# Later modulation blocks: row-block sums on VectorE, one product of ones per vector, half-block transfers

## The diff under test

The weights come as 40 half blocks of 4 x 128 rows (1 MB) into places in turn: three for the first 18, five for the next twelve, then two. VectorE multiplies each row block by its condition value, one value per partition, and adds it to a running sum of 128 x 512, one sum per vector: eight operations per half of 128 x 512 each for the first twelve blocks (both vectors), four for the last eight (the second layer's parts that need only `c`). TensorE then sums each vector's 128 rows with one product of ones, 32 rows wide, two products per block; for the last eight blocks both read the same sum. ScalarE's copy, the eight products per block and the 0/1 sum go. Halves 0 to 17 follow the sums of squares of the 18 groups on VectorE, halves 18 to 39 stand inside `normalise_heads`. TensorE's sums are placed after given groups: seven in qkv, five in gu, eight in gv. The first gv group now waits for twelve rows instead of twenty; the bias is read for 64 rows.

```diff
-        LATE0, LATE_B, LATE = 12, 11, 20
+        LATE, LATE_ONE = 20, 12
...
-        QKV_LATE = [1, 2, 4, 5, 7, 8, 10, 11, 13, 14, 16, 17]
-        def late_at(n):
-            w = rc[:, RD:RD + KT * COLS]
-            piece = [rc[:, RD + (KT + i) * COLS:RD + (KT + i + 1) * COLS] for i in range(4)]
-            return w.rearrange("p (k n) -> p k n", k=KT), piece[0], piece[1][0:2, :], piece[2 + n % 2][0:2, :]
+        LATE_SLOT = [*(h % 3 for h in range(18)), *((h - 18) % 5 for h in range(18, 30)), *(3 + h % 2 for h in range(30, 40))]
+        LATE_STORE = {**{2 * k + 6: (k,) for k in range(7)}, 24: (7,), 26: (8,), 28: (9,), 31: (10, 11), 35: (12,),
+                      37: (13,), 39: range(14, LATE)}
+        late_slots = [*(rc[:, RD + 2048 * i:RD + 2048 * (i + 1)].rearrange("p (k n) -> p k n", k=4) for i in range(3)),
+                      *(ra[:, 2048 * i:2048 * (i + 1)].rearrange("p (k n) -> p k n", k=4) for i in range(2))]
+        late_sums = [rc[:, 2 * RD:2 * RD + COLS], rc[:, 2 * RD + COLS:2 * RD + 2 * COLS],
+                     kvt[:, AT * COLS:AT * COLS + COLS], kvt[:, AT * COLS + COLS:AT * COLS + 2 * COLS]]
+        def late_users(h):
+            return [i for i in range(h) if LATE_SLOT[i] == LATE_SLOT[h]]
+        def late_rows(k):
+            r = slice(64 * (k % 2), 64 * (k % 2) + 64)
+            return ra[r, 5120:5120 + COLS], ra[r, 5120 + COLS:5120 + 2 * COLS]
+        def late_psum(k, v=None):
+            r = 64 * (k % 2)
+            b = bank(k % 2 if k < 7 or k >= 12 else 6 + k % 2)
+            return b[r:r + 64, :] if v is None else b[r + 32 * v:r + 32 * v + 32, :]
...
-            def late_load(k):
+            def late_load(h):
+                l, block = late_source(h // 2)
+                users = late_users(h)
+                if users:
+                    pool.wait_ge(*s_late_acc.at(0, users[-1] + 1))
+                elif h > 2:
+                    pool.wait_ge(*s_qkv_red.at(0, 3 * AT))
+                load(late_slots[LATE_SLOT[h]], cols(t["ada_w"][l], 0)(block)[:, 4 * (h % 2):4 * (h % 2) + 4, :],
+                     s_late_in[LATE_SLOT[h]])
+            def late_bias(k):
                 l, block = late_source(k)
-                w, _, _, bias = late_at(k)
-                if k:
-                    pool.wait_ge(*s_late_ps.at(0, k))
-                load(w, cols(t["ada_w"][l], 0)(block), s_late_in)
-                if k >= 2:
-                    pool.wait_ge(*s_late_row.at(0, k - 1))
-                load(bias, t["ada_b"][l:l + 1, block * COLS:(block + 1) * COLS].to_broadcast([2, COLS]), s_late_in)
+                load(late_rows(k)[1], t["ada_b"][l:l + 1, block * COLS:(block + 1) * COLS].to_broadcast([64, COLS]),
+                     s_late_bias[k % 2])
             def late_store(k):
                 l, block = late_source(k)
                 pool.wait_ge(*s_late_row.at(0, k + 1))
-                load(mods[l, :, block * COLS:(block + 1) * COLS], late_at(k)[2], s_late_out)
+                load(mods[l, :, block * COLS:(block + 1) * COLS], late_rows(k)[0][0:64:32, :], s_late_out)
+                if k + 2 < LATE:
+                    late_bias(k + 2)
...
-                    late_load(0)
-                    for k in range(1, LATE):
-                        late_load(k)
-                        late_store(k - 1)
-                    late_store(LATE - 1)
+                    for h in range(2 * LATE):
+                        late_load(h)
+                        if h < 2:
+                            late_bias(h)
+                        for k in LATE_STORE.get(h, ()):
+                            late_store(k)
...
-            def late_stage(k):
-                act.wait_ge(*s_late_ps.at(0, k + 1))
-                if k:
-                    act.wait_ge(*s_late_sum.at(0, k))
-                fn(late_at(k)[1], bank(0 if k < LATE_B else 6)).then_inc(s_late_st.sem, 1)
...
-                drain(s_gu_ps, l, s_gu_sb, lambda j, v, a, m: u_cm[:, j, a:a + m], 0, ACT.Gelu_apprx_tanh,
-                      (lambda j: late_stage(LATE0 + j)) if l == 0 else None)
+                drain(s_gu_ps, l, s_gu_sb, lambda j, v, a, m: u_cm[:, j, a:a + m], 0, ACT.Gelu_apprx_tanh)
                 if l == 0:
-                    act.wait_ge(*s_late_out.at(0, 16 * LATE))
+                    act.wait_ge(*s_late_acc.at(0, 30))
...
-            def late_part(k):
-                w, _, _, _ = late_at(k)
-                pe.wait_ge(*s_late_in.at(0, 32 * (k + 1)))
-                if k == LATE_B:
-                    pe.wait_ge(*s_qkv_sb.at(0, 16))
-                if k:
-                    pe.wait_ge(*s_late_st.at(0, k))
-                ada_block(bank(0 if k < LATE_B else 6), w).then_inc(s_late_ps.sem, 1)
             def late_sum(k):
-                pe.wait_ge(*s_late_st.at(0, k + 1))
-                if k:
-                    pe.wait_ge(*s_late_row.at(0, k))
-                pe.matmul(bank(1 if k < LATE_B else 7)[0:2, :], sel[:, :], late_at(k)[1],
-                          start=True, stop=True).then_inc(s_late_sum.sem, 1)
-            def late(k):
-                if k:
-                    late_sum(k - 1)
-                late_part(k)
+                last = 2 * k + 2
+                pe.wait_ge(*s_late_acc.at(0, last))
+                if k >= 2:
+                    pe.wait_ge(*s_late_row.at(0, k - 1))
+                if k == 12:
+                    pe.wait_ge(*s_gu_sb.at(0, KT - 1))
+                for v in range(2):
+                    rows = late_sums[2 * (k % 2) + v if k < LATE_ONE else k % 4]
+                    i = pe.matmul(late_psum(k, v), ones[:, 0:32], rows, start=True, stop=True)
+                i.then_inc(s_late_sum.sem, 1)
...
                 def qkv_late(g):
-                    if l == 0 and g in QKV_LATE:
-                        late(QKV_LATE.index(g))
+                    if l == 0 and g % 2 and 3 <= g <= 15:
+                        late_sum((g - 3) // 2)
+                def gu_late(j):
+                    if l == 0 and j in (0, 1, 3, 4, 6):
+                        late_sum(7 + (0, 1, 3, 4, 6).index(j))
+                def gv_late(g):
+                    if l == 0 and g in (0, 1, 2, 3, 4, 5, 7, 9):
+                        late_sum(12 + (0, 1, 2, 3, 4, 5, 7, 9).index(g))
                 for b in range(2):
                     token_major(s_qkv_ps, l, s_qkv_sb, b * n, n, ht, [s_cols_ready.at(l, 1)] if b == 0 else (),
                                 after=qkv_late)
                 token_major(s_qkv_ps, l, s_qkv_sb, 2 * n, AT, ht, (), after=qkv_late)
                 if l == 0:
-                    pe.wait_ge(*s_late_st.at(0, LATE_B))
-                    pe.wait_ge(*s_late_row.at(0, LATE_B))
-                channel_major(s_gu_ps, l, s_gu_sb, 2, 0, ht, l, [s_vec_sb.at(0, 1)] if l else (),
-                              after=(lambda j: late(LATE0 + j)) if l == 0 else None)
+                    pe.wait_ge(*s_late_row.at(0, 7))
+                channel_major(s_gu_ps, l, s_gu_sb, 2, 0, ht, l, [s_vec_sb.at(0, 1)] if l else (), after=gu_late)
+                for c in range(2):
+                    before = [s_qkv_sb.at(l, 2 * n + AT)] + ([s_late_row.at(0, 12)] if l == 0 else [])
+                    token_major(s_gv_ps, l, s_gv_sb, c * n, n, ht, () if c else before, after=gv_late)
                 if l == 0:
-                    late_sum(LATE - 1)
-                for c in range(2):
-                    before = [s_qkv_sb.at(l, 2 * n + AT)] + ([s_late_row.at(0, LATE)] if l == 0 else [])
-                    token_major(s_gv_ps, l, s_gv_sb, c * n, n, ht, () if c else before)
+                    pe.wait_ge(*s_late_row.at(0, LATE))
...
+            LATE_ROW = {2: 7, 4: 8, 6: 9, 8: 10, 9: 11, 11: 12, 12: 13, 13: 14, 14: 15, 15: 16, 16: 17, 17: 18}
+            def late_term(h, k, v, total):
+                w, c_ = late_slots[LATE_SLOT[h]][:, k, :], ccol[:, 4 * (h % 2) + k, v:v + 1]
+                if h % 2 == 0 and k == 0:
+                    return ts(total, w, c_, None, ALU.mult)
+                return stt(total, w, c_, total, op0=ALU.mult, op1=ALU.add)
+            def late_begin(h):
+                dve.wait_ge(*s_late_in[LATE_SLOT[h]].at(0, 16 * (len(late_users(h)) + 1)))
+                if h % 2:
+                    ch.meet()
+                    dve.wait_ge(*s_late_acc.at(0, h))
+            def late_half(h):
+                late_begin(h)
+                if h >= 4 and h % 2 == 0:
+                    dve.wait_ge(*s_late_sum.at(0, h // 2 - 1))
+                for k in range(4):
+                    for v in range(2):
+                        if k:
+                            ch.meet(back=1)
+                        last = late_term(h, k, v, late_sums[2 * (h // 2 % 2) + v])
+                        if (k, v) == (3, 1):
+                            last.then_inc(s_late_acc.sem, 1)
+                        else:
+                            ch.note(last)
+            def late_whole(b):
```

(43 more changed lines are left out.)

## What the kernel has to compute

```python
mod = (jax.nn.silu(c) @ ada_w[l] + ada_b[l])[:, None, :]
sh1, sc1, g1, sh2, sc2, g2 = jnp.split(mod, 6, axis=-1)
modc = jax.nn.silu(c_ctx) @ ada_w[l] + ada_b[l]
...
h = modulate(rms_norm(x, mix_pre_g[l]), sh1, sc1)
p = h @ w_in[l]                      # q, k, v, gu, gv, convolution, gates
q = apply_rope(q_heads(p, q_norm_g[l]), cos, sin)
k, v = kv_heads(p[..., K_OFF:GU_OFF], k_norm_g[l])
...
gu = jax.nn.gelu(p[..., GU_OFF:GV_OFF])
gv = rms_norm(jax.nn.gelu(p[..., GV_OFF:CG_OFF]), gmlp_norm_g)
...
x = x + g1 * rms_norm(y, mix_post_g[l])
h2 = modulate(rms_norm(x, ffn_pre_g[l]), sh2, sc2)
x = x + g2 * rms_norm(sq_relu_mlp(h2, w_ff1[l], w_ff2[l]), ffn_post_g[l])
```

## Baseline

| | |
|---|---|
| time, median of 3 | 4161.02 us (4155.6 to 4162.97) |
| profiled execution | 4161.34 us, span 4159.5 us |
| TensorE matmul busy, whole span | 3963.8 us (95%) |
| VectorE busy, whole span | 2078.0 us (50%) |
| share of the chain that ended last | TensorE 87%, VectorE 6%, ScalarE 3%, DMA 2% |

### Profiler output for the unedited kernel

One profiled execution on the slowest core, in us unless ns is written; L12 is line 12 of the kernel. 1 busy time (PEld: TensorE's weight loads), 2 busy tenths in 40 slices (PEclk: granted clock), 3 DMA queues, 4 the chain that ended last, 5 costly groups with the idle time before them and its releaser, 6 DMA issues.

```text
span 4159.5 us, 35490 instructions
## 1 busy us (share of the span) xinstructions
PE 3963.8 (95%) x13234; PEld 2213.6 (53%) x13234; DVE 2078.0 (50%) x3807; ACT 880.0 (21%) x1755; POOL 383.0 (9%) x234
## 2 busy tenths in 40 slices
PE   6999889999999999998999899999999899899999
PEld 3344555555554545554445444446666457756665
DVE  1130440599411555557134239814566546745666
ACT  2110530000121311112215200123111333432111
POOL 1110000055111000000000003520000001000000
PEclk8999999999999999999999999999999999999999
DMA  6552001111111111111120021222222211102222
GB/s 218 195 193 79 21 6 41 61 41 61 41 61 56 56 61 61 61 61 64 41 81 20 26 81 68 74 96 76 89 94 81 69 61 49 43 21 81 81 81 81
DMA packets 125112, 294.49 MB, mean 71 GB/s; under 512 B 5307, under 2 KB 13547, under 8 KB 124961
## 3 DMA queue, kind: packets, MB, share of 16 engines
q1 hardware_dynamic: 107920, 236.58, 16.2%
q0 software_dynamic: 17040, 55.81, 4.0%
HBM read 290.20 MB, written 2.18 MB: 70 GB/s over the span
## 4 chain that ended last, share of the span: by engine, by line
PE 87%; DVE 6%; ACT 3%; DMA 2%; issue 1%; POOL 0%; DVEq 0%; SPq 0%
PE psum L358 31%; PE psum L2167 31%; PE psum L2226 12%; PE psum L2161 3%; PE psum L1037 2%; PE psum L2271 2%; PE psum L2254 1%; DMA sb_rc<-in_ada_b 1%; ACT sb_rc L1923 1%; PE psum L2212 1%; DMA sb_ring<-in_ada_w 1%; PE psum L1138 1%; ACT sb_rb L1923 1%; PE psum L2255 1%; PE psum L1158 0%
## 5 line engine op out<-in xcount | busy, mean ns | idle before, releaser
L2167 PE MATMUL psum<-sb_ht,sb_ring 128*128 128x512 f32 (+1 forms) x2448 | 892.8, 526 | 0.0
L2167 PEld LDWEIGHTS psum<-sb_ht,sb_ring 128*128 128x128 f32 x2448 | 463.7, 190 | 423.6 <-issue 404.2
L2539 DVE SCALAR_TENSOR_TENSOR sb_rc<-sb_rc,sb_vec x960 | 475.6, 575 | 0.0
L358 PE MATMUL psum<-sb_ring,sb_rc 128*128 128x512 f32 x868 | 393.5, 595 | 7.5 <-DVE sb_rc L504 7.5
L1923 ACT ACTIVATE sb_rc<-psum 128x512 f32<-128x512 f32 (+3 forms) x331 | 167.3, 526 | 1094.7 <-DVE sb_ra L520 309.5
L2226 PE MATMUL psum<-sb_ring,sb_ht 128*128 128x512 f32 x832 | 366.9, 602 | 5.4 <-DVE sb_rc L2597 3.7
L1923 ACT ACTIVATE sb_kvt<-psum 128x512 f32<-128x512 f32 (+4 forms) x214 | 108.4, 532 | 935.9 <-PE psum L2167 761.6
L358 PE MATMUL psum<-sb_ht,sb_ring 128*128 128x256 f32 (+1 forms) x1152 | 305.6, 415 | 0.0
L2167 PE MATMUL psum<-sb_rc,sb_ring 128*128 128x512 f32 (+1 forms) x768 | 276.6, 522 | 4.4 <-ACT sb_rc L1923 2.5
L358 PEld LDWEIGHTS psum<-sb_ring,sb_rc 128*128 128x128 f32 x868 | 165.0, 191 | 217.2 <-issue 204.8
L2226 PEld LDWEIGHTS psum<-sb_ring,sb_ht 128*128 128x128 f32 x832 | 159.1, 193 | 211.9 <-issue 209.9
(11 more groups left out here) (364 smaller groups left out, 4435.5 us busy)
## 6 DMA issues: line engine op xcount, KB each, us to landing
sb_ring<-in_w_in SPq DMA_DIRECT2D x37, 2048.0 KB, 8.0
sb_ring<-in_w_ff SPq DMA_DIRECT2D x32, 2048.0 KB, 8.1
sb_rc<-in_ada_w POOLq DMA_DIRECT2D x20, 2048.0 KB, 8.3
sb_ring<-in_w_ffn SPq DMA_DIRECT2D x16, 2048.0 KB, 7.9
sb_ring<-in_ada_w SPq DMA_DIRECT2D x4, 2048.0 KB, 12.6
sb_ring<-in_w_gmlp_o SPq DMA_DIRECT2D x4, 2048.0 KB, 8.1
sb_ring<-in_w_attn_o SPq DMA_DIRECT2D x4, 2048.0 KB, 8.0
sb_ring<-in_w_conv_o SPq DMA_DIRECT2D x4, 2048.0 KB, 8.3
```

Of the source, the lines that this page charges most:

```text
L358: last = pe.matmul(bank(to, width), left[k], right[k], start=k == 0, stop=k == depth - 1)
L2167: last = pe.matmul(bank(b + v, m), ring[:, slot, k, j * P:(j + 1) * P], rhs[:, k, a:a + m], start=k == 0, stop=k == KT - 1)
L2539: step = stt(conv_slot(j, a, m), conv_slot(j + 1, a + k, m), vec[:, j, k:k + 1], conv_slot(j, a, m), op0=ALU.mult, op1=ALU.add)
```

## Timing with the edit

The kernel now needs 1.1% less time.

The changed kernel takes 4113.2 us (median; 4112.89 to 4119.53) against 4161.83 us for the kernel before (median of four): a ratio of 0.989, 95% interval 0.9873 to 0.9907. The profiled spans are 4111.1 us and 4159.5 us, 48.4 us apart.

What follows compares the result with a forecast made beforehand. The prediction took TensorE to bound qkv, gu and gv: replacing some 66 us of late modulation with 18 to 35 us of products of ones saves 31 to 48 us, with a few us of stalls, giving 4122 us (4107 to 4143 us).

Steps and rivals of the forecast that it cites:

- TensorE bounds the three stretches, and VectorE's new work fits beside it: In qkv, gu and gv: TensorE sets the time; VectorE's added 180 us and its 62 us fit the 313 to 330 us left.
- 0.70 us was the estimate: VectorE's 256 new operations of 512 columns: 0.70 us each, estimated from 0.575 us at 399 columns, some 180 us.
- Some 66 us of the stretches are the late modulation: Of 362 us in qkv, gu and gv, some 66 us are late blocks of at most 1.92 us, small sums and waits.
- the 15.8 us: At the end of gu: TensorE stands for most of 15.8 us until the last row is stored, the longest wait.
- The two products of ones take 0.9 us side by side, 1.75 us if not: TensorE's products left per late block: 0.9 us if the column groups run side by side, else 1.75 us; 18 to 35 us for twenty.
- A few us of stalls: Allowance of a few us for stalls, with VectorE nearly keeping TensorE's pace in qkv.
- the row which gv waits for comes about when gu ends: In gu: VectorE's work lets the row that gv waits for come about when gu ends.
- The 85.7 us of gv are products: In gv: weight products alone need 85.7 us of TensorE, part of 295.5 us for the three stretches.
- The other side: sums of 1.1 us each would make VectorE the pace: Running sums of 1.1 us or more: qkv, gu, gv follow VectorE at some 375 us, kernel about 4175 us; slower, chance 0.06.

## Afterwards

### Why the prediction was right, and which of its steps missed

The main cause: TensorE bounds qkv, gu and gv, and the change cut what the twenty late blocks take of it from 2.77 us to 0.98 us each, 36 us of the 48.6 us gained (4161.83 to 4113.2 us). With the products of ones issued three times in turn, 2.70 us a block, and all else as changed, the kernel took 4150.2 us, beside 4162.7 us for the kernel before: the gain of TensorE's time was gone, and 12.5 us remained. By the traces those are the waits (11.2 us before, 1.0 us after) and 2 us of slow clock at the start of gv; no run put them back alone. The gain needs the order too: with gv again waiting for all twenty rows the kernel took 4166.9 us, as slow as before, and TensorE waited 46.6 us for rows while VectorE finished its sums.

Point by point:

- *TensorE bounds the three stretches, and VectorE's new work fits beside it.* Right, with little room to spare. With three quarters of VectorE's sums left out the three stretches took 314.1 us against 313.7 us. VectorE was busy 230 us; some 242 us were forecast, and 5.6 us per qkv group where 6.6 us were. But in the 125 us between the first product of ones in gu and the last row that TensorE waited for in gv, VectorE was busy 115 us. An operation took 0.67 us where two vectors alternate (eight in 5.39 us) and about 0.78 us where each waits for the one before; 0.70 us was the estimate. That the estimate came close owes something to luck. It was drawn from a group of running multiply-adds with a mean of 0.575 us, read as 399 columns wide. By the kernel's code the group mixes the convolutions of both layers, 480 operations of 399 columns and 480 of 256. Taken apart by layer (shortest, median and longest in ns, then first and last start):

```profile
L2539 DVE SCALAR_TENSOR_TENSOR sb_rc<-sb_rc,sb_vec x480: 615/626/2184, 777.3 to 1070.1; - x160
L2539 DVE SCALAR_TENSOR_TENSOR sb_rc<-sb_rc,sb_vec x480: 468/476/1487, 2460.5 to 2674.1; - x160
```

A line through the two medians gives 0.745 us at 512 columns, and the records of the new operation have medians of 0.745 to 0.752 us. Two of them overlap a little where the vectors alternate, which gives the 0.67 us.
- *Some 66 us of the stretches are the late modulation.* Right in the whole, wrong in its parts. The forecast took the stretches less their products (its terms add up to 295.4 us, not 295.5). It read the 15.8 us between 324.74 us and the first gv product in the chain of waits as TensorE standing idle. The timeline of the kernel before shows TensorE there (start, length, line, what it waited for):

```profile
321.78 10.59 PE L2167 MATMUL psum<-sb_ht,sb_ring 128*128 128x512 f32 x32
...
335.77 1.02 PE L2198 MATMUL psum<-sb_rc,sb_sel 128*2 128x512 f32 x2 [0.74 <-ACT sb_rc L1923]
340.54 3.75 PE L2226 MATMUL psum<-sb_ring,sb_ht 128*128 128x512 f32 x4 [3.75 <-DVE sb_rc L2597]
```

TensorE multiplied gu until 332.4 us, then the last block and its sums, and waited 4.5 us in all. The longer wait was for the last row to be made, not stored; that row stood behind the store of the row before. The chain had gone over to VectorE at 324.74 us, and its piece of 8.7 us called "issue" was VectorE's idle time ahead of a row. All waits of TensorE in the three stretches come to 11.2 us, and 55.5 us were its work on the blocks, 2.77 us each.

- *The two products of ones take 0.9 us side by side, 1.75 us if not.* 0.98 us: side by side. The forecast gave 18 to 35 us for twenty blocks; its 4122 us answers to about the middle, 26 us, and 19.6 us were measured. This is most of the 9 us between 4122 us and the 4113 us measured. The Trainium skill, in "TensorEngine Tiling (Array Packing)", section "Key Properties", says that tiles of the array run matmuls independently and in parallel; the trace agrees, with four instructions in 0.98 us where one after another they would take 4 x 0.44 = 1.75 us.
- *A few us of stalls.* 1.0 us. The forecast that the row which gv waits for comes about when gu ends was close: TensorE waited 0.7 us for it.
- *The 85.7 us of gv are products.* 2.1 us too many: the granted clock was 0.50 for 4.5 us after the wait ahead of gv, and 0.83 in the next 5 us. The Trainium skill, in "TensorE: Matmul & The Clock Gate", Part 1, says that the array's clock has a slow and a fast level, 1.2 and 2.4 GHz, and that recent activity decides between them. The trace agrees, 0.50 after a wait of 3.75 us and 1.00 again among the products that followed; the change took this cost away with the wait.
- *The other side: sums of 1.1 us each would make VectorE the pace.* The operations took 0.67 to 0.78 us, so this did not come. The sum behind it does not come out either: the change's 256 operations at 1.1 us and VectorE's 62 us of before are 344 us, and the 375 us that the forecast gave the three stretches would need 1.22 us each. Still, the last blocks were near it: with 64 operations more there, 50 us of VectorE, the kernel took 4157.2 us, and TensorE waited 35 us for rows.

### What to carry to other kernels

Where one engine bounds a stretch, count its own time per unit of work and its own waits, engine by engine; a gap in the chain of waits can belong to another engine while the bound one still works. Work moved to an engine with idle time pays one for one only if the gates behind it are placed so that its later finish is not waited for: the same move with the old gate gained nothing. An engine's busy share says little of how late its last result may come.

### What the runs showed of the hardware that was not expected

The order of small products matters. Twelve instructions of 32 columns of the array and 512 elements took 3.58 us when six of one vector came first and then six of the other, and 2.70 us when the vectors alternated; the kernel as a whole differed by 15 us (4165.6 and 4150.2 us). In the trace of the longer run, in the block at 196.4 us, the instructions run one at a time for the first and the last 0.9 us and two at a time in between; where the vectors alternate they run two at a time throughout. Why two at a time begin only then is open.
